# Ten of the modulation products of a two-layer decoder trunk on VectorE instead of TensorE

### What does this kernel compute?

```python
def reference(x, c, ada_w, ada_b, ...):
    for l in range(DEPTH):
        mod = jax.nn.silu(c) @ ada_w[l] + ada_b[l]
        sh1, sc1, g1, sh2, sc2, g2 = jnp.split(mod[:, None, :], 6, axis=-1)
        h = rms_norm(x, norm_mix[l]) * (1.0 + sc1) + sh1
        x = x + g1 * token_mixing(h, w_in[l], ...)
        h = rms_norm(x, norm_ffn[l]) * (1.0 + sc2) + sh2
        f = swiglu(h, ...) if l % 2 == 0 else moe_ffn(h, ...)
        x = x + g2 * f
    return rms_norm(x, final_norm)
```

### Which lines change?

Ten of the 24 pairs leave TensorE. VectorE takes each as eight steps: a raw block of 128 x 512, times the column of silu(c) that belongs to it, added to a running sum `part`. Four small products with a matrix of ones then sum `part` over the partitions. Three such pairs lie in the last sixteen steps of each mix (`v` loads one, `p` is two steps, `t` the sums), in place of pairs that lay earlier in the mix (three in the first, one in the second) and of two pairs of the dense layer. Four lie in the last four blocks of the dense layer, and are summed together in the gap before the second mix. So the dense layer keeps no pair on TensorE, and its gate row comes between gate and up of the second block. The loading queue waits for `part_step` where a buffer held such a pair.

```diff
-e1:8 > r1.0 | b1:8 > r1.0 | b2:8 > g1.1 | b3:8 > g1.1 | > g1.1 | > g1.1 | > g2.0 | o:2 > g2.0 | > g2.0 | > g2.0 |
-> r1.1 | > r1.1 | > r2.0 | > r2.0 | > g2.1 | > g2.1 | > g2.1 | > g2.1 | m > r2.1 | > r2.1
+e1:8 > r1.0 | b1:8 > r1.0 | b2:8 > g1.1 | b3:8 v p > g1.1 | p > g1.1 | p > g1.1 | p > g2.0 | o:2 v > g2.0 | p t > g2.0 | p > g2.0 |
+p > r1.1 | p > r1.1 | v p t > r2.0 | p > r2.0 | p > g2.1 | p > g2.1 | > g2.1 | t > g2.1 | m > r2.1 | > r2.1
...
-KEPT = [(0, 2, 3, 4, 5, 6), (0, 2, 4, 6)]
+KEPT = [(0, 2, 3), (0,)]
...
-BEHIND_DENSE = [0, 2, 0, 2, 2, 2]
+DENSE_PAIRS = {8: 2, 13: 2, 19: 2, 25: 2}
...
                 if g - RAW in b.adas and not b.raw.loops:
-                    sp.wait_ge(ada_used, b.adas.index(g - RAW) + 1)
+                    n, c = divmod(b.adas.index(g - RAW), 2)
+                    if n in ON_DVE:
+                        sp.wait_ge(part_step, KB * ON_DVE.index(n) + CK * (c + 1))
+                    else:
+                        sp.wait_ge(ada_used, 2 * on_pe(n) + c + 1)
...
+            def part_sums(dst, at, i):
+
+                pe.wait_ge(part_step, KB * (i + 1))
+                for k in range(CK):
+                    ins = mm(dst[:, at + k * 8:at + k * 8 + 8], part[i % 4][:, k * P:(k + 1) * P], ones[:, 0:8])
+                return ins
...
                     pe.wait_ge(out_read, 2)
-                    ada_pair(ADA + FIRST)
+                    dst = take_A()
+                    for i in range(len(DENSE_PAIRS)):
+                        ins = part_sums(dst, i * 8 * CK, IN_DENSE + i)
+                    ins.then_inc(A_full, 1)
+                    ada_pair(START)
                     rows_T(0, 2)
                     ada_sum_early()
-                    ada_pair(ADA + FIRST + 1)
+                    ada_pair(START + 1)
...
                         gate_up(pA[0:n], G, g_free, chunks, kb, width, ...)
-                        if f < 2:
-                            ada_ended(b.hl.n // 2 - chunks)
+                        if f == 1:
+                            evacuated(b.O, O_free, 2)
+                            gate_row(l, 5, True)
                         gate_up(pA[2:2 + n], U, u_free, chunks, kb, width)
-                        if f < 2:
-                            ada_ended(b.hl.n // 2 - chunks)
                         if f == 1:
-                            ada_ended(b.hl.n // 2)
-                            evacuated(b.O, O_free, 2)
-                            evacuated(b.T, T_free, 2)
-                            gate_row(l, 5, True)
                             evacuated(b.T, T_free, 2)
...
+            def part_steps(count):
+
+                for _ in range(count):
+                    i, at = divmod(n_step[0], KB)
+                    c, k = divmod(at, CK)
+                    g = b.adas[2 * ON_DVE[i] + c]
+                    if k == 0:
+                        dve.wait_ge(landed[b.raw.slot(g)], (b.raw.before(g) + 1) * 16)
+                    w, by, to = raw[b.raw.slot(g)][:, k * W:(k + 1) * W], csilu[:, at:at + 1], part[i % 4]
+                    if at == 0:
+                        V.tensor_scalar(to[:, :], w, by, None, ALU.mult).then_inc(part_step, 1)
+                    else:
+                        dve.wait_ge(part_step, n_step[0])
+                        V.scalar_tensor_tensor(to[:, :], w, by, to[:, :], ALU.mult, ALU.add).then_inc(part_step, 1)
+                    n_step[0] += 1
...
-                normalise(2 if l else None)
+                normalise(2 if l else None, dense_pairs if l else None)
...
+                        elif sub == "p":
+                            part_steps(2)
+                        elif sub == "t":
+                            part_columns(*T_in(), n_part, 1)
+                            n_part += 1
...
                         use(chunks)
-                        if f < 2:
-                            ada_ended(b.hl.n // 2 - chunks)
+                        if f == 1:
+                            gate_rows_late()
+                        if f > 1:
+                            part_steps(CK)
                         use(chunks)
-                        if f < 2:
-                            ada_ended(b.hl.n // 2 - chunks)
+                        if f > 1:
+                            part_steps(CK)
                         hidden(f, n)
                         lo_a(f, n)
```

More of the change, by code:

```diff
@@ L269, in behind @@
     for subs, kind, which, i in MIXES[l]:
-        if ("d", 0) in subs:
+        if ("d", 0) in subs or ("v", 0) in subs:
             out[-1] += 2
@@ L289 @@
 BEHIND = {l * LAYER_CHUNKS + i: n for l in range(DEPTH) for i, n in enumerate(BEHIND_MIX[l])}
-BEHIND |= {MIX_CHUNKS + i: n for i, n in enumerate(BEHIND_DENSE)}
+BEHIND |= {MIX_CHUNKS + i: n for i, n in DENSE_PAIRS.items()}
 BEHIND |= {c - 1: 4 for c in (MIX_CHUNKS, LAYER_CHUNKS, LAYER_CHUNKS + MIX_CHUNKS)}
@@ L297, with on_pe @@
 QUAD = P // CK
[L300 to L326, removed]
+MIXED = [[sub for subs, *_ in MIXES[l] for sub, _ in subs if sub in ("d", "v")] for l in range(DEPTH)]
+GAPS = [FIRST + len(MIXED[0]), 2 * ADA - 2]
+START = GAPS[0] + 2 + len(DENSE_PAIRS)
+assert START + 2 + len(MIXED[1]) == GAPS[1] and GAPS[0] + 2 == ADA and START == ADA + FIRST
+ON_DVE = ([FIRST + i for i, sub in enumerate(MIXED[0]) if sub == "v"] + list(range(ADA, START))
+          + [START + 2 + i for i, sub in enumerate(MIXED[1]) if sub == "v"])
+IN_DENSE = ON_DVE.index(ADA)
+def on_pe(n):
+    return n - sum(m < n for m in ON_DVE)
+T_USES = {"k0": 1, "k2": 1, "o": 2, "s": 1, "t": 1}
 O_USES = {"k3": 1, "f1": 1, "d": 1}
@@ L449, in build @@
         a_T = [sb(f"a_T{i}", [P, CK, SEQ], at=area + at) for i, at in enumerate((20480, 28672))]
+        part = [sb(f"part{i}", [P, W], at=work + at) for i, at in enumerate((18432, 20480, 22528, 16384))]
         aTd_hi = [sb(f"aTd_hi{i}", [P, CK, SEQ], F32R, at=work + 8192 * i) for i in range(2)]
@@ L510, in build @@
         ada_used = sem("ada_used")
+        part_step = sem("part_step")
         dve_link = sem("dve_link")
@@ L644, in _ @@
                     for sub, _ in subs:
-                        if sub == "d":
+                        if sub in ("d", "v"):
                             for _ in range(2):
@@ L701, in experts @@
                         up(0, 0)
-                        sp.wait_ge(ada_used, 2 * DEPTH * 2 * ADA // 2)
+                        sp.wait_ge(ada_used, 2 * (DEPTH * ADA - len(ON_DVE)))
+                        sp.wait_ge(part_step, KB * len(ON_DVE))
                         with rounds(sp, 0, NE - 1, {b.raw: EFB * 6}) as e:
@@ L823, in gate_row @@
                     ins.then_inc(T_full if late else A_full, 1)
[L825 to L833, removed]
             def head(c0, h, t, w=HD):
@@ L1095, in _ @@
                     pe.wait_ge(out_read, 2)
-                    ada_pair(ADA + FIRST)
+                    dst = take_A()
[3 more added lines that the diff above has]
+                    ada_pair(START)
                     rows_T(0, 2)
                     ada_sum_early()
-                    ada_pair(ADA + FIRST + 1)
+                    ada_pair(START + 1)
                 n_h[0] += 4
-                n_pair = FIRST if l == 0 else ADA + FIRST + 2
+                n_pair = FIRST if l == 0 else START + 2
+                n_part = 0 if l == 0 else IN_DENSE + len(DENSE_PAIRS)
                 for subs, kind, which, i in MIXES[l]:
@@ L1131, in _ @@
                             ada_sum()
+                        elif sub == "t":
+                            part_sums(take_T(), 0, n_part).then_inc(T_full, 1)
+                            n_part += 1
                         elif sub == "m":
@@ L1156, in _ @@
                 last_output()
-                gap = 10 if l == 0 else 2 * ADA - 2
+                gap = GAPS[l]
                 rows_T = lambda q0, q1: turn8(lambda t, k: y[:, t, k * P:(k + 1) * P], q0, q1, y_ready, 4 * l + 2)
@@ L1532, in ada_copy @@
             def ada_copy(n):
-                act.wait_ge(ada_used, 2 * n + 2)
+                act.wait_ge(ada_used, 2 * on_pe(n) + 2)
                 v = b.O.take()
@@ L1538, in _ @@
             skip(b.raw, 2 * EARLY)
[L1539 to L1547, removed]
             n_norm, n_hf, n_dev = [0], [0], [0]
@@ L1670, in _ @@
                 if l:
-                    ada_copy(ADA + FIRST)
+                    skip(b.A, 1)
+                    ada_copy(START)
                     skip(b.O, 1)
@@ L1681, in first @@
                             skip(b.O, 1)
-                hi_columns(early(ADA + FIRST + 1) if l else first)
-                n_pair = FIRST if l == 0 else ADA + FIRST + 2
+                hi_columns(early(START + 1) if l else first)
+                n_pair = FIRST if l == 0 else START + 2
                 last = None
@@ L1721, in _ @@
                             n_pair += 1
-                        elif sub == "s":
+                        elif sub in ("s", "t"):
                             skip(b.T, 1)
@@ L1877, in split_to, with part_columns @@
```

(31 more changed lines are left out.)

### What does the profiler show before the change?

The page is one execution under the profiler, slowest core; times in us unless marked ns, Lnnn a source line. Parts: engine busy times, 40 slices in busy tenths (PEclk is TensorE's granted clock), DMA queues, the critical chain, the costliest instruction groups (busy, mean ns, idle before and its releaser), DMA issues.

```text
span 1958.3 us, 29535 instructions
## 1 busy us (share of the span) xinstructions
PE 1880.5 (96%) x10802; PEld 1438.2 (73%) x10802; DVE 1478.7 (76%) x1531; ACT 1143.9 (58%) x1245; POOL 95.6 (5%) x134
## 2 busy tenths in 40 slices
PE   5999999999999999999999999999999999999996
PEld 3877778789987777787676676766767767667774
DVE  3766576745567665757888889888888898988888
ACT  2554554334435555542667767677677676767773
POOL 0620100000005201000000000000000000000000
PEclk9999999999999999999999999999999999999998
DMA  8846435585557544353999999999999999999993
GB/s 312 304 166 221 170 128 175 204 314 194 189 179 241 211 152 151 125 176 133 340 347 360 350 348 353 350 350 355 341 357 356 337 351 347 360 358 335 358 361 133
DMA packets 275637, 533.09 MB, mean 272 GB/s; under 512 B 10768, under 2 KB 23392, under 8 KB 275424
## 3 DMA queue, kind: packets, MB, share of 16 engines
q1 hardware_dynamic: 275552, 531.91, 76.5%
HBM read 530.83 MB, written 1.05 MB: 272 GB/s over the span
## 4 chain that ended last, share of the span: by engine, by line
PE 83%; DVE 9%; ACT 3%; DMA 2%; DVEq 2%; issue 1%; SPq 1%; ACTq 0%
PE pA L748 17%; PE pA L749 16%; PE pA L750 16%; PE pA L753 8%; PE pO L748 5%; PE pO L749 5%; PE pO L750 5%; PE pO L753 5%; PE pT L806 3%; DVE w_lo L1877 2%; DVE wide_lo L1922 1%; DMA tab<-in_tables 1%; DVEq L2526 1%; ACT w_hi L1455 1%; ACT wide_hi L1455 1%
## 5 line engine op out<-in xcount | busy, mean ns | idle before, releaser
L1922 DVE TENSOR_TENSOR wide_lo<-raw,wide_hi 128x2048 fp32r<-128x2048 f32 x336 | 761.7, 2291 | 120.6 <-ACT wide_hi L1455 101.2
L1455 ACT ACTIVATE wide_hi<-raw 128x2048 fp32r<-128x2048 f32 x336 | 644.5, 1921 | 211.6 <-PE pO L750 118.0
L1455 ACT ACTIVATE w_hi<-raw 128x1024 fp32r<-128x1024 f32 (+1 forms) x242 | 251.5, 1046 | 327.7 <-PE pA L750 223.6
L1877 DVE TENSOR_TENSOR w_lo<-raw,w_hi 128x1024 fp32r<-128x1024 f32 (+1 forms) x242 | 295.5, 1236 | 158.5 <-ACT w_hi L1455 151.0
L748 PE MATMUL pA<-wide_hi,x_lo 128*96 128x512 f32 x896 | 356.3, 398 | 1.7 <-DVE wide_lo L1922 1.0
L749 PE MATMUL pA<-wide_lo,x_hi 128*96 128x512 f32 x896 | 353.7, 395 | 0.0
L750 PE MATMUL pA<-wide_hi,x_hi 128*96 128x512 f32 x896 | 351.1, 392 | 0.0
L748 PE MATMUL pA<-w_hi,h_lo 128*128 128x512 f32 (+2 forms) x560 | 226.7, 405 | 14.9 <-DVE w_lo L1877 10.9
L749 PE MATMUL pA<-w_lo,h_hi 128*128 128x512 f32 (+2 forms) x560 | 217.2, 388 | 0.0
L750 PE MATMUL pA<-w_hi,h_hi 128*128 128x512 f32 (+2 forms) x560 | 217.1, 388 | 0.0
L748 PEld LDWEIGHTS pA<-wide_hi,x_lo 128*96 128x96 f32 x896 | 144.6, 161 | 65.3 <-issue 3.5
(11 more groups left out here) (275 smaller groups left out, 2237.8 us busy)
## 6 DMA issues: line engine op xcount, KB each, us to landing
raw<-in_moe_w SPq DMA_DIRECT2D x336, 1024.0 KB, 6.7
raw<-in_w_in SPq DMA_DIRECT2D x56, 1024.0 KB, 6.3
raw<-in_ada_w SPq DMA_DIRECT2D x48, 1024.0 KB, 6.4
raw<-in_ffn_w SPq DMA_DIRECT2D x33, 1024.0 KB, 5.0
raw<-in_w_out SPq DMA_DIRECT2D x8, 1024.0 KB, 5.0
raw<-in_cmp_k_w SPq DMA_DIRECT2D x4, 1024.0 KB, 7.8
raw<-in_cmp_v_w SPq DMA_DIRECT2D x4, 1024.0 KB, 11.1
raw<-in_w_read_nsa SPq DMA_DIRECT2D x4, 1024.0 KB, 6.0
```

Of the source, the lines that this page charges most:

```text
L1455: return nc.scalar.activation(dst, src, ACT.Copy)
L1877: V.tensor_tensor(w_lo[m][:, 0:n], raw[s][:, i * n:(i + 1) * n], w_hi[m][:, 0:n].bitcast(F32), ALU.subtract).then_inc(raw_done, 1)
L1922: V.tensor_tensor(wide_lo[m][:, :], raw[g][:, :], wide_hi[m][:, :].bitcast(F32), ALU.subtract).then_inc(raw_done, 2)
```

### How long did it take before?

| | |
|---|---|
| median of three executions | 1961.74 us (1961.16 to 1961.96) |
| the profiled execution's own time | 1960.09 us |
| its span | 1958.3 us |
| TensorE busy (PE) | 1880.5 us, 96% |
| VectorE busy (DVE) | 1478.7 us, 76% |
| ScalarE busy (ACT) | 1143.9 us, 58% |
| share of the chain that ended last | PE 83%, DVE 9%, ACT 3%, DMA 2% |
| HBM traffic | 272 GB/s over the span, 340 to 360 in the experts' stage |

### What was expected?

It took TensorE to set the time where the change acts: 24 us removed, less 5 for new sums, 3 for steps in the tails and 1 for columns and scale, net 15, so 1946 us; range 1938 to 1957.

### Faster or slower?

The edit cost 2.4% of the run time.

The change made the kernel slower: 2008.56 us (2006.67 to 2013.95, five executions) against 1961.96 us (1961.16 to 1965.83), a ratio of 1.024 with a 95% interval of 1.022 to 1.0261. The forecast was 1946 us. The profiled execution took 2013.95 us, with a span of 2011.9 us.

The account below looks back on a forecast made before the run.

Parts of the forecast that it names:

- the price of the eight steps: VectorE in the tails: eight steps a pair at about 0.74 us, charged at 1.5 us for each tail.
- the weights split ahead: VectorE in the tails: three halves split ahead were to hide some of the added steps' time; no separate size.
- room there: VectorE in the dense layer: there is room for the added steps; nothing was charged for them.
- The sums of these pairs: TensorE between layers: the four dense pairs are summed while it waits anyway, so only six pairs count, 5 us.
- The rival that the forecast named: Both tails: VectorE becomes the limit; steps of 1.5 us run each 18 us over, about 1970 us; slower had 0.08.
- the gate row's wait of 2.13 us: TensorE in the dense layer: the gate row's 2.13 us wait for the last column sum goes.
- TensorE's idle time in that layer: TensorE in the dense layer's window: it loses only about 2.5 us, so it sets the time.
- The small sums: TensorE, new sums of each pair: at most 1.7 us a pair, half taken as an estimate, 5 us for six.
- The 3.33 us: TensorE's gate row: sixteen products with 128 columns take 3.33 us, 0.21 us each, used to bound the new sums.

Follow-up runs that it names:

- run 18: Not a kernel or run: part of "two tails that run 18 us over", where "run" is a verb and 18 us is the forecast rival's overrun in each tail.

### Why was the prediction wrong?

The main cause: VectorE takes a modulation pair in eight small steps, and until these are done, the pair keeps two of the six 1 MB buffers through which all weights pass in one ordered queue. The weights behind it are issued too late. Two kernels that differ in one line, the loading queue's wait for those steps, took 1945.13 us without it and 2009.62 us with it, 64.5 us apart; both do all the steps, loads and sums, and both leave the modulation of the ten blocks out. (They ran on two chips, on which the kernel before took 1961.63 and 1963.32 us.) The change itself took 2008.56 us, the kernel before 1961.96 us.

**The step that failed: the price of the eight steps, 1.5 us for each tail (the last sixteen steps of a mix) and nothing in the dense layer.** The forecast took the steps as work on an engine, asked only whether VectorE had room, and counted on the weights split ahead to hide some of it. It left out that the steps also decide when buffers come free. The diff showed it: the loading queue's wait for `ada_used`, which TensorE had met in a burst of 1.95 us for a whole pair, became a wait for `part_step`, with two part steps in each step of the mix. In place of those 3 us, the queue's wait cost 20.8 us in the first mix, 12.4 us in the last four blocks of the dense layer and 28.0 us in the gap and the second mix, by the profiles of the two kernels that differ in it. In the trace after, ScalarE waited 32.7 us for loads in the first tail, where before and without the wait it waited for none.

**Why it closes into a loop.** The kernel has VectorE split weights ahead of their use (w_lo), and its instructions run in the order in which they stand. The split it stands at needs a load, the load needs a buffer, and the buffer needs part steps that come behind that split. In the trace after, steps end at 315.73 us, the load goes out at 315.76, ScalarE rounds from 320.80, the split starts at 321.89 after 6.16 us of idling, and the steps behind it end at 327.15 us, where the next load goes out: 11.4 us for two steps of the mix that took 5.6 us. Inside the loop a step's duration counts: seventy steps narrowed by 32.7 us in all made the kernel 28.6 us faster (1979.93 us), though VectorE was then idle for almost half of the tail. Doing all eight steps of a tail pair at once, the same work with a shorter hold, gave 1976.08 us.

**The dense layer.** The forecast found room there. There was room on VectorE and none in the buffers. The dense part alone, with the mixes as before, took 1971.55 us, 1.0046 of the time before (1.0032 to 1.0059). Its first blocks got 13.8 us shorter, its last four 15.9 us longer, and the stretch behind 8.5 us longer: there ScalarE waited 11.5 us for the next layer's first weights, which were queued behind the loads that the last pair had held up. The sums of these pairs were taken as free in the gap, where TensorE waits anyway; they took 6.97 us there behind 4.93 us of idling, and 4.47 us without idling when the queue didn't wait for the steps.

**The rival that the forecast named** was a full VectorE with long steps, at about 1970 us (by the forecast's own terms, two tails that run 18 us over come to about 1980 us). The condition didn't come about: a step took 0.752 us, against 0.74 in the sum and 1.5 in the rival. And a full VectorE did no harm: without the queue's wait it was busy for 39.2 us of a tail of 43 us, and TensorE had no gap there; with the wait it was busy for 34.2 of 57 us. So in the slower tail every engine is busy for a smaller share of the time. The Trainium skill, page Perfetto Trace Analysis, section Identifying the Most-Contended Engine, takes VectorE's occupancy as a fair measure of how near it is to its limit. These two tails agree as far as it goes: at 60% VectorE was not at its limit. They also show that 91% need not hold up TensorE, and that an engine at 60% can still be a link of the chain that does. The same page, section Optimization Strategy, says that the same gap repeating on the engine that should be saturated can mean too few buffers for the next tile. This case's trace agrees in part: with the wait, TensorE's gaps in the first tail were 2.41, 9.42, 3.20 and 1.95 us, so they come back but are not the same, and buffers were what the loads waited for; whether more of them would help was not tried.

**What was right, and what was luck.** The forecast of 15 us faster and 1946 us lies next to the 1945.13 us of the kernel without the wait, a ratio of 0.9911 (0.9894 to 0.9927). The agreement is partly luck, since two stages were off in opposite ways. The dense layer's first blocks gained 13.9 us where the sum had 11 us: four pairs of 1.95 us, their transposes and the gate row's wait of 2.13 us as forecast, and besides them a gate row of 1.95 instead of 3.33 us and about 1.2 us of smaller waits. The forecast read TensorE's idle time in that layer as 2.5 us, which is what 400 to 425 us shows; from 378 to 577 us it was 4.0 us. The first mix, for which the sum comes to a gain of 2.7 us, was 1.1 us longer without the wait, though three pairs left TensorE there. The traces show what took it back: the pairs and transposes were 6.5 us less and the new sums 2.9 us more; 1.6 us were lost before the place of the first missing pair; and twice, from about 195 and 243 us, eight products in a row went out 0.43 us apart instead of 0.23, which comes to about 3.2 us, with the granted clock at 0.83 from 190 to 200 and from 240 to 250 us instead of 1.00.

**TensorE's clock** came with the loss but didn't start it. In the first tail after the change it was 1.00 from 316 to 320 us, while TensorE had already begun its wait of 9.42 us; it was 0.50 (1.2 GHz) from 324 to 328 us and 1.00 (2.4 GHz) from 332 to 336 us, after TensorE had worked without a gap from 327 us. The eight sums that ended the wait took 1.85 us, against 0.95 us at 1.00. Without the queue's wait the clock was 1.00 throughout the tail. What the lower clock cost as a whole was not measured. The Trainium skill, page TensorE: Matmul & The Clock Gate, section What's actually happening, says that the throttled state is the default and that activity releases it. The order here agrees: idling, then the low clock, then work, then the high one.

### What carries over to other kernels?

When work moves to another engine, ask what its inputs keep occupied and until when, not only whether the engine has time: a consumer that takes a shared buffer bit by bit lengthens the hold, and in an ordered loading queue everything behind it waits. Look in the diff for waits of the loading queue whose signaller changes, and follow the circle from that signal to the load, to the consumer, and back to the signal; if the signaller stands in order behind work that needs the load, the circle's length sets the pace. Two ways out suggest themselves. Letting the slow consumer read at once gave back 32.5 us here, but left the kernel at 1976.08 us, slower than before, with the dense layer's holds untouched. Giving it buffers of its own was not tried.

### What did the runs show of the hardware?

The small sums cost more for their width than expected: eight products with 8 columns, each with a load of 128 x 128 float32, took 0.95 us in the tail when the queue did not wait for the part steps, 0.12 us each. Sixteen products with 128 columns and the same loads took 1.95 us, 0.12 us each as well, both at a granted clock of 1.00: sixteen times fewer columns saved nothing. The first is TensorE's timeline in the kernel without that wait, the second in the kernel after:

```profile
302.76 0.95 PE L748 MATMUL pT<-tab,part 128*128 128x8 f32 x8
...
428.42 1.95 PE L748 MATMUL pT<-tab,mod 128*128 128x128 f32 x16
```

The 3.33 us from which the forecast took 0.21 us for each of these sixteen had been measured right behind a wait, with the clock at 0.64 from 421 to 425 us.

Taking products off TensorE went with a lower clock elsewhere. The five kernels without the three pairs in the first mix show a granted clock of 0.83 from 190 to 200 us and from 240 to 250 us, the two with them 1.00, though TensorE's waits in these stretches are the same (2.10 and 1.06 us before, 2.08 and 1.06 us in the kernel without the queue's wait). The first stretch, before and in the kernel without the queue's wait: us from the start, busy us (and instructions) of TensorE's products and loads, VectorE, ScalarE and GpSimd, then the granted clock, the DMA engines' busy share and GB/s:

```profile
190.00:200.00 10.00, 7.90 (x98) 5.58 (x97) 7.33 (x12) 5.34 (x16) 0.00 (x0) 1.00 0.29 105
190.00:200.00 10.00, 7.92 (x32) 6.04 (x31) 5.55 (x10) 3.83 (x11) 0.00 (x0) 0.83 0.35 107
```

Why the clock fell there was not tested.

And VectorE's first step of a pair, which multiplies one tile by a column, took 0.481 us where the steps that also add a second tile took 0.752 us, for the same 128 x 512 float32 elements, all of it in the same memory.
